# GLA gate math of four blocks in one batch, and a two-stage pipeline over the blocks

## The chip, the cores and the metric

The program runs on all 8 cores of one Trainium2 chip, each core on its own half of one of four sequences; the cores exchange nothing. The metric is the device time of the slowest core in microseconds. A core has five engines with a queue each, run in order: PE (matrix engine), ACT (ScalarE), DVE (VectorE), POOL (GpSimd) and SP (it only issues DMA transfers here; ACT and POOL issue some too).

## The reference

One decoder layer. Its middle is what matters here: gated linear attention (GLA) with 4 heads, key width 64, value width 128, in chunks of 64 (the kernel takes 128 rows at a time).

```python
log_a = log_sigmoid(g_lr @ gla_w_gate + gla_b_gate) / 16
b = cumsum(log_a)                    # within a chunk
q_dec, k_inv, k_end = q*exp(b), k*exp(-b), k*exp(b_last - b)
a_intra = where(tril, q_dec @ k_inv.T, 0)
o = a_intra @ v + q_dec @ state      # state of the chunks before
state = exp(b_last) * state + k_end.T @ v
o = rms_norm_per_head(o) * gla_norm_g * silu(r)
```

Beside it stand stick-breaking attention over all earlier rows, an output projection, two layer norms and a convolutional GLU.

## The kernel before

A core walks through 4096 rows in 8 tiles of 512 rows, and each tile in 4 blocks of 128. Tiles 0 to 2 only build keys, values and the GLA state. Tile 3 also yields its last block (block 15, HALO_BLK), and tiles 4 to 7 are the core's own output rows. The phases of a tile are A (input projections), B (the GLA gate stage and recurrence), C (attention), D (output projection, norm), E and F (feed-forward). C of a tile is interleaved with E and F of the tile before.

The order of the work is the order in which the Python code issues it: a small scheduler (Sched) gives every instruction to its engine's list and adds semaphore waits from the buffer names that it reads and writes. S.barrier() makes every engine wait for the last instruction of every other engine and for the last transfer of every DMA ring, as far as it hasn't waited for them already. Tiles 0 to 3 run A, B, A, B ... without a barrier between; from tile 4 on there is one ahead of A and one behind B, none between them.

Phase A of a tile loads four blocks of x through SP, transposes them on PE, and 32 copies on DVE (with MODP) put them into HT; then weight slices (win_s) are loaded and multiplied. Phase B does per block, with matmul results in PSUM: the gate projection (LRA x WGA), Exp and Ln on ACT (EU, LL), cumulative sums by matmul (bb from CF's TRIS, bd from SUPS), Exp on ACT (EB, ENB, ED and the decay), products on DVE (KI, KE, QD). A full block, one whose output is wanted, then multiplies QD with KI, masks (AM), multiplies with GV and with the state S2B, and normalises (OC, SQ, SS4, with Ln and Exp on ACT). Every block ends with four updates of the state S2 and its copy to bf16, S2B.

Behind each block up to six jobs are taken from the list `deferred` (76 in all: 54 casts of weights w_in, w_gate and w_up on POOL's queue, then 22 w_down jobs). With six per block, casts fall behind all blocks of tiles 0 and 1 and block 0 of tile 2, and w_down jobs behind the other three blocks of tile 2 (18) and block 0 of tile 3 (4). A cast is issued as

```python
ld(WG_S[fc], src, ["S2B"], [("WG_S", fc)], q="pool")
```

where "S2B" is there to time it: it reads no data of S2B, but the scheduler takes it for a reader, so the next write of S2B waits for it. A w_down job loads a slice through ACT's queue, multiplies it on DVE (128x1024) and stores it through ACT's queue.

Of the kernel before, what the change touches and what calls it, by code (L numbers as in the profile page):

```python
# [147 lines left out]
def build_program(debug=None):  # L148
# [262 lines left out]
    EU = cv.take([P, 256], F32)  # L411
    LL = cv.take([P, 256], F32)
    EB = cv.take([P, 2, 128], F32)
    ENB = cv.take([P, 2, 128], F32)
    ED = cv.take([P, 256], F32)
    QD = cv.take([P, 2, 128], BF16)
    KI = cv.take([P, 2, 128], BF16)
    KE = cv.take([P, 256], BF16)
    AM = cv.take([P, 2, 2, 128], BF16)
    OC = cv.take([P, 2, 2, 128], F32)  # L420
# [91 lines left out]
    def phase_B(wt):  # L512
        for j in range(4):
            blk = 4 * wt + j
            full = blk >= HALO_BLK
# [4 lines left out]
            act(LL, EU, AF.Ln, ["EU"], ["LL"], bias=1.0)  # L520
            bb, bkb = nb()
            for g2 in range(2):
                mm(bb[:, g2 * 128:(g2 + 1) * 128], LL[:, g2 * 128:(g2 + 1) * 128], TRIS, True, True, ["LL", "CF"], [bkb])
            bd, bkd = nb()
            mm(bd[:, 0:256], SUPS, LL, True, True, ["LL", "CF"], [bkd])
            bb3 = bb[:, 0:256].rearrange("p (g t) -> p g t", g=2)
            if full:
                act(EB, bb3, AF.Exp, [bkb], ["EB"], bias=float(np.log(0.125)))
# [4 lines left out]
            vtt(KE, GK[:, j, :], ED, ALU.mult, [("GK", j), "ED"], ["KE"])
            if full:
                jq = j if wt >= 4 else 3
                vtt(QD, GQT[:, :, jc], EB, ALU.mult, ["GQT", "EB"], ["QD"])
# [23 lines left out]
                vtt(SQ, OC, OC, ALU.mult, ["OC"], ["SQ"])  # L560
                S.op("dve", lambda e: e.reduce_sum(out=STAT[:, 8:12], in_=SQ.rearrange("p r g t -> p (r g) t"), axis=AX.X),
                     ["SQ"], ["SS4"])
                vts(STAT[:, 8:12], STAT[:, 8:12], 1.0 / 128.0, RMS_EPS, ALU.mult, ALU.add, ["SS4"], ["SS4"])
                act(STAT[:, 8:12], STAT[:, 8:12], AF.Ln, ["SS4"], ["SS4"])
                act(STAT[:, 8:12], STAT[:, 8:12], AF.Exp, ["SS4"], ["SS4"], scale=-0.5)
# [441 lines left out]
```

How the kernel before makes its waits and increments, by code:

```python
    def replay(self, ename, h):  # L139
        for waits, fn, inc in self.eng[ename]["insts"]:
            for n, v in waits:
                h.wait_ge(self.sems[n], v)
            if fn is not None:
                ins = fn(h)
                ins.then_inc(self.sems[inc[0]], inc[1])
```

## Time and profile before

| what | value |
|---|---|
| median of 2 runs | 3617.41 us (3616.88 to 3617.94) |
| the profiled execution | 3618.8 us |
| its span on the slowest core | 3617.2 us (all cores 3592.3 to 3617.2) |
| PE, DVE, ACT, POOL busy | 61%, 44%, 42%, 8% of the span |
| mean granted clock of PE | 0.813 on that core |
| gate stages (B) of tiles 0, 1, 2, 3 | from 285.6, 392.9, 496.9, 687.1 us |
| gate stages (B) of tiles 4 to 7 | 48.7 to 48.9 us each |

All rows below come from that execution. The shares of busy time are means over phases with different limits; what an edit in phase B is worth is read from phase B: who waits for whom there, and what comes next.

### The profile page before, as it was taken

The page shows a single profiled execution, that of the slowest core. Times are in us where ns is not written, and L with a number is a line of the kernel's source. Part 1 is how long each engine was busy: PE and PEld are TensorE (multiplying, and loading weights), DVE is VectorE, ACT ScalarE, POOL GpSimd, SP SyncE. Part 2 cuts the span into 40 slices and gives each one's busy share as a digit, 9 for nine tenths or more (in the row PEclk, how much of TensorE's full clock was granted, in tenths as well). Part 3 has the DMA queues.
Part 4 walks back from the last instruction along what each step waited for, and adds up shares of the span by engine and source line. Part 5 has one row for each costly group of instructions (what it writes and reads, how often), then busy time and mean ns, then how long its engine had stood idle before and what let it go on. Part 6 is the DMA issues. An engine that isn't in the chain of part 4 may idle for free.

```text
span 3617.2 us, 45434 instructions; the slowest of 8 cores (3592.3 to 3617.2 us)
## 1 busy us (share of the span) xinstructions
PE 2196.7 (61%) x13060; PEld 1108.1 (31%) x13060; DVE 1585.8 (44%) x3629; ACT 1536.4 (42%) x2278; POOL 305.9 (8%) x270
## 2 busy tenths in 40 slices
PE   4923541564756637677673767777546777675663
PEld 0312321343422224333231433333224333332221
DVE  0033333332443364555336455533465455334792
ACT  0000000071169901688660058876401888775130
POOL 1002210000000000122000002200000111000150
PEclk9866775755879967899996879998867999998787
DMA  9439763303300022111442311124311111243222
GB/s 198 146 121 119 125 144 116 100 1 105 100 1 1 1 93 65 53 52 36 129 126 72 100 44 46 46 76 122 120 66 64 44 41 37 78 124 118 83 71 76
DMA packets 208100, 294.80 MB, mean 81 GB/s; under 512 B 92386, under 2 KB 92531, under 8 KB 207219
## 3 DMA queue, kind: packets, MB, share of 16 engines
q1 hardware_dynamic: 127460, 248.34, 22.1%
q0 software_dynamic: 74064, 26.25, 6.0%
q10 hardware_dynamic: 6336, 17.30, 1.5%
q8 instruction: 114, 1.87, 0.2%
q14 instruction: 126, 1.03, 0.1%
HBM read 293.45 MB, written 34.11 MB: 91 GB/s over the span
## 4 chain that ended last, share of the span: by engine, by line
PE 38%; DMA 20%; DVE 16%; ACT 12%; issue 12%; DVEq 1%; POOL 0%; ACTq 0%; SPq 0%; POOLq 0%
PE PP L246 37%; ACT ARENA L252 11%; DMA ARENA<-wd_s 9%; DVE ARENA L255 5%; DVE ARENA L259 5%; DMA wu_s<-w_ff_up 2%; DMA ARENA<-w_down 2%; DMA ARENA<-w_ada 2%; DMA ARENA<-win_s 2%; DVE ARENA L262 2%; DMA ARENA<-wout_s 1%; DVE ARENA L266 1%; DVE S L262 1%; DMA ARENA<-wg_s 1%; DMA ARENA<-w_out 1%
## 5 line engine op out<-in xcount | busy, mean ns | idle before, releaser
L246 PE MATMUL PP<-ARENA 128*128 128x512 bf16 (+4 forms) x5064 | 1028.7, 352 | 443.0 <-DMA ARENA<-wd_s 118.6
L252 ACT ACTIVATE ARENA<-PP 128x1024 f32<-128x1024 f32 (+3 forms) x1251 | 902.2, 744 | 585.2 <-PE PP L246 478.0
L246 PE MATMUL PP<-ARENA,KT 128*128 128x512 bf16 (+2 forms) x1920 | 609.7, 367 | 387.9 <-ACT ARENA L252 349.8
L252 ACT ACTIVATE ARENA<-ARENA 128x1024 bf16<-128x1024 f32 (+7 forms) x882 | 645.1, 733 | 406.6 <-DVE ARENA L725 157.2
L246 PEld LDWEIGHTS PP<-ARENA 128*128 128x128 bf16 (+2 forms) x5064 | 469.7, 102 | 896.8 <-issue 641.3
L255 DVE TENSOR_SCALAR STAT<-PP 128x4 f32<-128x4 f32 (+3 forms) x512 | 81.9, 160 | 734.3 <-PE PP L246 733.4
L246 PEld LDWEIGHTS PP<-ARENA,KT 128*128 128x128 bf16 x1920 | 180.5, 103 | 673.4 <-issue 576.6
L246 PE MATMUL PP<-ARENA,NEGUB 128*128 128x512 bf16 (+1 forms) x960 | 356.4, 371 | 0.0
L252 ACT ACT_TABLE_LOAD x12 | 15.4, 1283 | 785.2 <-PE PP L246 780.3
L259 POOL TENSOR_TENSOR ARENA<-ARENA 128x512 f32<-128x512 f32 (+1 forms) x176 | 220.2, 1251 | 1157.5 <-ACT ARENA L252 422.6
L266 DVE COPY ARENA<-PP 128x512 f32<-128x512 f32 (+5 forms) x249 | 139.8, 565 | 377.4 <-PE PP L246 332.8
L259 DVE TENSOR_TENSOR ARENA<-ARENA,STAT 128x256 f32<-128x256 f32 (+3 forms) x450 | 213.3, 474 | 67.7 <-ACT STAT L252 23.9
L249 PE MATMUL PP<-CF,ARENA 128*128 128x128 f32 x392 | 83.1, 394 | 242.3 <-DVE ARENA L255 118.5
L259 DVE TENSOR_TENSOR ARENA<-ARENA 128x256 bf16<-128x256 f32 (+3 forms) x205 | 137.8, 686 | 178.3 <-ACT STAT L252 83.3
L246 PEld LDWEIGHTS PP<-VA,ARENA 128*128 128x128 bf16 x3264 | 178.2, 102 | 101.6 <-issue 20.8
L246 PE MATMUL PP<-VA,ARENA 128*128 128x65 bf16 x3264 | 200.7, 199 | 9.8 <-DVE STAT L255 9.2
L255 DVE TENSOR_SCALAR ARENA<-PP,MODP 128x128 bf16<-128x128 f32 x392 | 157.5, 409 | 71.1 <-PE PP L249 28.0
L259 DVE TENSOR_TENSOR ARENA<-ARENA,PP 128x256 f32<-128x256 f32 (+2 forms) x416 | 168.9, 406 | 44.8 <-DVE ARENA L259 1.8
L262 DVE SCALAR_TENSOR_TENSOR ARENA<-ARENA,SMALL 128x512 f32<-128x512 f32 (+1 forms) x184 | 158.6, 862 | 52.3 <-DMA ARENA<-w_out 33.6
L246 PE MATMUL PP<-ARENA,NEGONESB 128*128 128x512 bf16 (+1 forms) x408 | 155.6, 381 | 0.0
L249 PEld LDWEIGHTS PP<-CF,ARENA 128*128 128x128 f32 x392 | 72.7, 211 | 254.1 <-issue 254.1
L246 PE MATMUL PP<-CF,ARENA 128*128 128x128 f32 (+1 forms) x224 | 53.5, 381 | 153.3 <-ACT ARENA L252 152.3
(65 smaller groups left out, 1262.6 us busy)
## 6 DMA issues: line engine op xcount, KB each, us to landing
ARENA<-wd_s SPq DMA_DIRECT2D x286, 256.0 KB, 2.7
ARENA<-wg_s SPq DMA_DIRECT2D x110, 256.0 KB, 2.6
ARENA<-win_s SPq DMA_DIRECT2D x50, 512.0 KB, 4.0
ARENA<-xw SPq DMA_DIRECT2D x49, 512.0 KB, 6.6
ARENA<-w_ada SPq DMA_DIRECT2D x12, 2048.0 KB, 12.8
ARENA<-wu_s SPq DMA_DIRECT2D x88, 256.0 KB, 2.6
ARENA<-win_s SPq DMA_DIRECT2D x78, 256.0 KB, 3.9
ARENA<-w_down ACTq DMA_DIRECT2D x22, 512.0 KB, 3.6
```

Source lines behind the costliest of these rows:

```text
L246: return S.op("pe", lambda e: e.matmul(out, lhsT=lhsT, rhs=rhs, start=start, stop=stop), reads, writes)
L249: return S.op("pe", lambda e: e.transpose(out=out, in_=in_, identity=ident), reads, writes)
L252: return S.op("act", lambda e: e.activation(out=out, in_=in_, func=func, bias=bias, scale=scale), reads, writes)
L255: return S.op(eng, lambda e: e.tensor_scalar(out=out, in0=in0, scalar1=s1, scalar2=s2, op0=op0, op1=op1), reads, writes)
L259: return S.op(eng, lambda e: e.tensor_tensor(out=out, in0=in0, in1=in1, op=op), reads, writes)
L262: return S.op(eng, lambda e: e.scalar_tensor_tensor(out=out, in0=in0, scalar=scalar, in1=in1, op0=op0, op1=op1), reads, writes)
L266: return S.op(eng, lambda e: e.tensor_copy(out=out, in_=in_), reads, writes)
```

## The change

Phase B computes the gates of the four blocks of a tile together: four LRA matmuls, one Exp and one Ln over 1024 columns, eight and four cumulative-sum matmuls, one Exp each for ENB4, EB4 (only where an output is wanted), DEC4 and ED4, and one product each for KI4, KE4 and QD4. The rest of a block is split into pre(j) (scores, mask, the block's contribution kv to the state) and post(j) (output, state update, norm, then the six deferred jobs), issued in the order pre(0), pre(1), post(0), pre(2), post(1), pre(3), post(2), post(3). In post(j) the state update stands ahead of the norm. The buffers of the gates are four times as large, and lie where phase A has its x, HT and weight slices; so an S.barrier() is added at the head of phase A and at the head of phase B. The matmul results of phase B go round all eight PSUM banks.

```diff
+    baseA = cv.off
     XBs = [cv.take([P, D], F32) for _ in range(4)]
     HT = cv.take([P, 8, 512], BF16)
...
+    cv.off = baseA
+    LL4 = cv.take([P, 4, 256], F32)
+    EB4 = cv.take([P, 2, 512], F32)
...
     def phase_A(wt):
+        S.barrier()
...
     def phase_B(wt):
+        S.barrier()
+        PU4, PB4, PD4 = PP[0], PP[1], PP[2]
+        for j in range(4):
+            mm(PU4[:, j * 256:(j + 1) * 256], LRA[0:33, j * 128:(j + 1) * 128], WGA[0:33, :], True, True,
+               ["LRA", "WGA"], [("PB", j // 2)])
+        act(LLf, PU4[:, :], AF.Exp, [("PB", 0), ("PB", 1)], ["LL4"], scale=-1.0)
+        act(LLf, LLf, AF.Ln, ["LL4"], ["LL4"], bias=1.0)
...
+        act(ENB4, pb3, AF.Exp, pbk, ["ENB4"], scale=-1.0)
+        if anyfull:
+            act(EB4, pb3, AF.Exp, pbk, ["EB4"], bias=float(np.log(0.125)))
...
+        act(ED4.rearrange("p j f -> p (j f)"), PD4[:, :], AF.Exp, [("PB", 4), ("PB", 5)], ["ED4"])
+        vtt(KI4, GKT, ENB4, ALU.mult, ["GKT", "ENB4"], ["KI4"])
+        vtt(KE4, GK, ED4, ALU.mult, [("GK", j) for j in range(4)] + ["ED4"], ["KE4"])
...
+            for h in range(4):
+                g2, r0 = h // 2, (h % 2) * 64
+                vstt(S2[r0:r0 + 64, g2, :], S2[r0:r0 + 64, g2, :], DEC4[r0:r0 + 64, g2, j:j + 1],
+                     bk_[r0:r0 + 64, h * 128:(h + 1) * 128], ALU.mult, ALU.add, ["S2", "DEC4", bkk], ["S2"])
+            vcopy(S2B[:], S2[:], ["S2"], ["S2B"])
...
             for _ in range(6):
                 if deferred:
                     deferred.pop(0)()
+        cs = {0: pre(0)}
+        for j in range(4):
+            if j + 1 < 4:
+                cs[j + 1] = pre(j + 1)
+            post(j, cs.pop(j))
```

What stands in the queue of DVE in phase B of tile 0 (S2B is the bf16 state, S the state, CAST its copy), from the end of phase A to the start of the next phase A (MODP):

```order
 L255 TENSOR_SCALAR ARENA<-PP,SMALL 128x256 x8
-L259 TENSOR_TENSOR ARENA<-ARENA 128x256 x2
-L262 SCALAR_TENSOR_TENSOR S<-S,STAT,PP 64x128 x4
-L266 CAST S2B<-S 128x256
-L259 TENSOR_TENSOR ARENA<-ARENA 128x256 x2
-L262 SCALAR_TENSOR_TENSOR S<-S,STAT,PP 64x128 x4
-L266 CAST S2B<-S 128x256
+L259 TENSOR_TENSOR ARENA<-ARENA 128x1024 x2
+L262 SCALAR_TENSOR_TENSOR S<-S,ARENA,PP 64x128 x4
+L266 CAST S2B<-S 128x256
+L262 SCALAR_TENSOR_TENSOR S<-S,ARENA,PP 64x128 x4
```

The products of all four blocks (KI4, KE4) now stand in front of the first state update, and between the writes of S2B nothing but updates is left.

The same queue with the semaphores that each instruction waits for, at the head of phase A of tile 1, before (d_pool are the eight rings of POOL's transfers):

```order
L266 CAST S2B<-S 128x256 [waits s_dve,d_pool5,d_pool6,d_pool7,d_pool0,d_pool1,d_pool2]
L262 SCALAR_TENSOR_TENSOR S<-S,STAT,PP 64x128 [waits s_dve,s_pe]
L262 SCALAR_TENSOR_TENSOR S<-S,STAT,PP 64x128 [waits s_dve] x3
L266 CAST S2B<-S 128x256 [waits s_dve,d_pool3,d_pool4,d_pool5,d_pool6,d_pool7,d_pool0]
L255 TENSOR_SCALAR ARENA<-PP,MODP 128x128 [waits s_pe]
```

The same place of DVE's queue now:

```order
L266 CAST S2B<-S 128x256 [waits s_dve,d_pool5,d_pool6,d_pool7,d_pool0,d_pool1,d_pool2]
L262 SCALAR_TENSOR_TENSOR S<-S,ARENA,PP 64x128 [waits s_dve,s_pe]
L262 SCALAR_TENSOR_TENSOR S<-S,ARENA,PP 64x128 [waits s_dve] x3
L266 CAST S2B<-S 128x256 [waits s_dve,d_pool3,d_pool4,d_pool5,d_pool6,d_pool7,d_pool0]
L255 TENSOR_SCALAR ARENA<-PP,MODP 128x128 [waits d_pool1,d_pool2,d_pool3,d_pool4,d_pool5,d_pool6,s_pe]
```

The first copy of phase A has taken on six waits for rings of POOL, those of the casts behind block 3.

The queue of SP at the same place, x loads (xw) of tile 1, before:

```order
L272 DMA ARENA<-win_s 128x2x1024 [waits d_sp0,s_pe]
L272 DMA ARENA<-xw 128x1024 [waits d_sp3]
L272 DMA ARENA<-xw 128x1024 [waits d_sp4]
L272 DMA ARENA<-xw 128x1024 [waits d_sp5]
L272 DMA ARENA<-xw 128x1024 [waits d_sp6]
L272 DMA ARENA<-win_s 128x1024 [waits d_sp10]
```

The same place of SP's queue now:

```order
L272 DMA ARENA<-win_s 128x2x1024 [waits d_sp0,s_pe]
L272 DMA ARENA<-xw 128x1024 [waits s_pe,s_dve,d_sp1,d_sp2,d_sp3,d_sp4,d_sp5,d_sp6,d_sp10,d_sp11,d_sp12,d_sp13,s_act,d_pool0,d_pool1,d_pool2,d_pool3,d_pool4,d_pool5,d_pool6,d_pool7]
L272 DMA ARENA<-xw 128x1024 x3
L272 DMA ARENA<-win_s 128x1024 x4
L272 DMA ARENA<-win_s 128x1024 [waits d_sp7,s_pe]
```

The first x load of a tile waited for an earlier transfer of its own ring; it now waits for PE, DVE, ACT and all eight rings of POOL.

## Rows read from the trace of the kernel before

**Rows 1.** Chain that ended last, 285 to 650: start us, us, what.

```profile
299.51 11.69 DMA win_s<-w_in
...
331.14 11.08 DMA wu_s<-w_ff_up
```

**Rows 2.** Windows, tiles 0, 1, 4: us; PE PEld DVE ACT POOL busy; PEclk, DMA, GB/s.

```profile
285.60:342.60 57.00, 19.99 (x77) 13.93 (x76) 10.23 (x29) 7.81 (x21) 15.45 (x18) 0.55 0.98 110
392.90:446.80 53.90, 18.08 (x77) 12.42 (x76) 10.19 (x29) 6.46 (x20) 15.45 (x18) 0.61 1.00 111
976.30:1025.00 48.70, 22.37 (x97) 11.92 (x96) 29.35 (x72) 10.68 (x34) 0.00 (x0) 0.55 0.00 1
```

**Rows 3.** Timeline, DVE, tile 0: start us, us, what [idle before <-releaser].

```profile
294.68 0.29 DVE L266 CAST S2B<-S 128x256 bf16<-128x256 f32 x1
...
311.29 0.29 DVE L266 CAST S2B<-S 128x256 bf16<-128x256 f32 x1 [10.60 <-DMA win_s<-w_in]
...
342.31 0.29 DVE L266 CAST S2B<-S 128x256 bf16<-128x256 f32 x1 [12.28 <-DMA wu_s<-w_ff_up]
342.64 15.90 DVE L255 TENSOR_SCALAR ARENA<-PP,MODP 128x128 bf16<-128x128 f32 x32
```

**Rows 4.** Timeline, all engines, first block of tile 1.

```profile
392.93 0.70 PE L246 MATMUL PP<-WGA,LRA 33*128 33x256 f32 x2
393.18 0.48 DVE L255 TENSOR_SCALAR ARENA<-PP,SMALL 128x256 bf16<-128x256 f32 x1 [0.39 <-PE PP L246]
393.78 0.38 ACT L252 ACTIVATE ARENA<-PP 128x256 f32<-128x256 f32 x1 [75.92 <-PE PP L246]
...
394.92 0.68 PE L246 MATMUL PP<-CF,ARENA 128*128 128x128 f32 x4 [1.29 <-ACT ARENA L252]
...
396.13 0.39 ACT L252 ACTIVATE ARENA<-PP 128x256 f32<-128x256 f32 x1
...
397.50 1.22 PE L246 MATMUL PP<-WGA,LRA 33*128 33x256 f32 x2
...
399.89 0.29 DVE L266 CAST S2B<-S 128x256 bf16<-128x256 f32 x1 [0.52 <-DVE S L262]
```

**Rows 5.** Timeline, ACT: a pass over 1024 columns in phase C.

```profile
2798.35 1.02 ACT L252 ACTIVATE ARENA<-PP 128x1024 f32<-128x1024 f32 x1 [5.22 <-PE PP L246]
```

**Rows 6.** Timeline, DVE, tile 2: products of the w_down jobs.

```profile
520.90 1.22 DVE L259 TENSOR_TENSOR ARENA<-ARENA 128x1024 bf16<-128x1024 f32 x1
...
548.87 1.22 DVE L259 TENSOR_TENSOR ARENA<-ARENA 128x1024 bf16<-128x1024 f32 x1 [4.35 <-DMA ARENA<-w_down]
...
557.71 1.23 DVE L259 TENSOR_TENSOR ARENA<-ARENA 128x1024 bf16<-128x1024 f32 x1
```

**Rows 7.** DMA issues at 327 to 332 and 343 to 348.5: median us to landing.

```profile
wu_s<-w_ff_up POOLq DMA_DIRECT2D x3, 256.0 KB, 9.2
...
wu_s<-w_ff_up POOLq DMA_DIRECT2D x3, 256.0 KB, 8.7
```

**Rows 8.** Timeline, SP and DVE: start of phase A of tile 5, behind a barrier.

```profile
1343.67 1.74 SPq L272 DMA_DIRECT2D ARENA<-xw  x4
...
1348.78 1.45 DVE L255 TENSOR_SCALAR ARENA<-PP,MODP 128x128 bf16<-128x128 f32 x3 [5.54 <-PE PP L249]
```

**Rows 9.** DMA issues over the span: the stores of the w_down jobs.

```profile
wd_s<-ARENA ACTq DMA_DIRECT2D x22, 256.0 KB, 2.1
```

**Rows 10.** Timeline, ACT's queue and DVE, gate stage of tile 3.

```profile
692.55 0.34 ACTq L272 DMA_DIRECT2D ARENA<-w_down  x1
...
741.09 0.29 DVE L266 CAST S2B<-S 128x256 bf16<-128x256 f32 x1
```

**Rows 11.** Timeline, DVE: a full block of tile 4.

```profile
1004.62 0.76 DVE L259 TENSOR_TENSOR ARENA<-PP,CF 128x256 bf16<-128x256 f32 x2 [0.62 <-PE PP L246]
1006.66 0.95 DVE L266 COPY ARENA<-PP 128x256 f32<-128x256 f32 x2 [1.28 <-PE PP L246]
...
1013.85 0.42 DVE L259 TENSOR_TENSOR ARENA<-ARENA 128x256 bf16<-128x256 f32 x1
```

More of the change, by code:

```diff
@@ L410, in build_program @@
     SR = cv.take([P, 4, 512], F32)
[L411 to L420, printed above, removed]
+    baseA = cv.off
+    XBs = [cv.take([P, D], F32) for _ in range(4)]
+    HT = cv.take([P, 8, 512], BF16)
+    RA = [cv.take([P, 8, 128], BF16) for _ in range(4)]
+    RB = [cv.take([P, 2, 8, 128], BF16) for _ in range(2)]
+    endA = cv.off
+    cv.off = baseA
+    LL4 = cv.take([P, 4, 256], F32)
+    EB4 = cv.take([P, 2, 512], F32)
+    ENB4 = cv.take([P, 2, 512], F32)
+    ED4 = cv.take([P, 4, 256], F32)
+    DEC4 = cv.take([P, 2, 4], F32)
+    QD4 = cv.take([P, 2, 512], BF16)
+    KI4 = cv.take([P, 2, 512], BF16)
+    KE4 = cv.take([P, 4, 256], BF16)
+    AMs = [cv.take([P, 2, 2, 128], BF16) for _ in range(2)]
+    OCs = [cv.take([P, 2, 2, 128], F32) for _ in range(2)]
     SQ = cv.take([P, 2, 2, 128], F32)
+    SS4s = [cv.take([P, 4], F32) for _ in range(2)]
     endAB = cv.off
@@ L512, in phase_B @@
     def phase_B(wt):
+        S.barrier()
+        fulls = [4 * wt + j >= HALO_BLK for j in range(4)]
+        anyfull = any(fulls)
+        PU4, PB4, PD4 = PP[0], PP[1], PP[2]
         for j in range(4):
-            blk = 4 * wt + j
-            full = blk >= HALO_BLK
-            jc = slice(j * 128, (j + 1) * 128)
-            bu, bku = nb()
-            mm(bu[:, 0:256], LRA[0:33, jc], WGA[0:33, :], True, True, ["LRA", "WGA"], [bku])
-            act(EU, bu[:, 0:256], AF.Exp, [bku], ["EU"], scale=-1.0)
@@ L520, in phase_B @@
[L520 to L528, printed above, removed]
@@ new lines, in phase_B @@
+        LLf = LL4.rearrange("p j f -> p (j f)")
+        act(LLf, PU4[:, :], AF.Exp, [("PB", 0), ("PB", 1)], ["LL4"], scale=-1.0)
+        act(LLf, LLf, AF.Ln, ["LL4"], ["LL4"], bias=1.0)
+        for g2 in range(2):
+            for j in range(4):
+                mm(PB4[:, g2 * 512 + j * 128:g2 * 512 + (j + 1) * 128], LL4[:, j, g2 * 128:(g2 + 1) * 128], TRIS,
+                   True, True, ["LL4", "CF"], [("PB", 2 + g2)])
+        for j in range(4):
+            mm(PD4[:, j * 256:(j + 1) * 256], SUPS, LL4[:, j, :], True, True, ["LL4", "CF"], [("PB", 4 + j // 2)])
@@ L538, in phase_B, with pre @@
+        vtt(KE4, GK, ED4, ALU.mult, [("GK", j) for j in range(4)] + ["ED4"], ["KE4"])
+        if anyfull:
+            q0 = 0 if wt >= 4 else 384
+            vtt(QD4[:, :, q0:512], GQT[:, :, q0:512], EB4[:, :, q0:512], ALU.mult, ["GQT", "EB4"], ["QD4"])
+        def pre(j):
+            jc = slice(j * 128, (j + 1) * 128)
+            c = {}
+            if fulls[j]:
+                bas = [nb("all"), nb("all")]
                 for h in range(4):
@@ L560, in phase_B @@
[L560 to L565, printed above, removed]
+                    vcopy(OC[:, par], bo[:, 0:256].rearrange("p (g t) -> p g t", g=2), [bko], [ock])
@@ L584, in phase_B @@
                     deferred.pop(0)()
+        cs = {0: pre(0)}
+        for j in range(4):
+            if j + 1 < 4:
+                cs[j + 1] = pre(j + 1)
+            post(j, cs.pop(j))
     def phase_C(wt):
```

70 lines of the change are left out of this document (37 added, 33 removed).

## The prediction

> **What bounds the kernel now.** The place of the change is eight stretches, one per tile of 512 rows: the GLA gate stage phase_B. I first read the chain that ended last over tiles 0 to 2. Its longest pieces there are transfers: in the gate stage of tile 0 the chain runs through the casts of weights that `deferred` puts on POOL's queue, 11.7 and 11.1 us at a time [rows 1]. The windows say why: in the gate stages of tiles 0 and 1 the 16 DMA engines are 98 and 100% busy, while PE is busy for 35 and 34% of the time and DVE and ACT for less than a fifth [rows 2]. VectorE's order in time shows how the transfers get into the chain [rows 3]. The copy to S2B of block 1 sits idle for 10.6 us until a cast lands. The casts of a block name S2B as something they read, so the next block's write of S2B waits until all six have landed. S2B is written at 294.68, 311.29 and 342.31 (block 3): 16.6 us for the first burst of six casts, 15.5 for each of the other two. The fourth burst delays nobody: VectorE starts on the next tile's inputs at 342.64, and the burst runs beside phase A.
>
> From tile 4 on there are no casts (DMA share 0.00) and the stage takes 48.7 us for four blocks with VectorE busy for 29.35 of it [rows 2]. That stage is a chain through the engines, with VectorE carrying the most.
>
> **The change, part by part.** *Gate math of four blocks at once.* Before, block 0 of tile 1 goes from its first gate matmul to the write of S2B in 6.96 us (392.93 to 399.89), since only one block's gates must be ready [rows 4]. Now all four blocks' gates come first. Step by step, from the last matmul of phase A:
> - The new barrier between A and B makes PE wait for VectorE's last copy, which ends at 393.66, 0.73 us after PE went on [rows 4]; I take 0.9 us, with 0.3 to 1.6 as ends.
> - Four LRA matmuls instead of one: the first takes 0.70 us, the next one 1.22 at 397.50 [rows 4], with the clock down, so 2.8 us or, with the clock down for all, 4.9.
> - Exp and Ln on 1024 columns. One such ACT pass takes 1.02 us [rows 5], so both with their hand-overs 2.3 us; for 256 columns the two and their hand-overs took 1.14 (393.78 to 394.92) [rows 4].
> - The cumulative sums PB4 and PD4: one block took 1.21 us from its first matmul to ED's start (394.92 to 396.13) [rows 4]. Four are 4.8 at that rate and, by the ratio of the two LRA matmuls, 8.4 with the clock down. The mean granted clock over such stages is 0.55 to 0.61 [rows 2], that is at the lower of its two levels (1.2 of 2.4 GHz) for most of them, and PE now idles for the 2.3 us of ACT (3.6 with a table load) ahead of these matmuls and is then dense. I take 6.0.
> - From ED to S2B 3.76 us as before [rows 4], plus 0.6 for ED4 (1.02 for 0.39) and 0.8 for KE4 (a 1024-column product takes 1.22 [rows 6]; for one of 256 I estimate a third).
>
> Sum 0.9 + 2.8 + 2.3 + 6.0 + 3.8 + 1.4 = 17.2 us, against 6.96: the first S2B of a tile comes 10.2 us later. In tile 0 it was 9.1 us (a table load, which stays, and the clock already low) and becomes 18.5: 9.4 later. With the clock up throughout and the short barrier it is 1.8 us less; with it low throughout 5.3 more.
>
> The Trainium skill, "VectorE: DVE Perf Modes", in its section on the TRN2 errata, says that VectorE and ScalarE pay a fixed extra latency per instruction and advises tiles of at least 512 elements. The trace agrees (four ACT passes of 0.38 [rows 4] are 1.5, one of four times the columns 1.02); by that rule alone the batch would gain some 2 us per tile. What it leaves out is that one block's passes are ready sooner than four blocks' are.
>
> *The barrier at the head of phase A.* This is the dear part. S.barrier() waits for every DMA ring, so phase A of tile 1 can't issue its x loads until the fourth burst of casts has landed, nor prefetch them during phase B as SP did. The fourth burst: 15.5 us like the others, less half a microsecond since casts issued in it landed in a median of 8.7 us against 9.2 [rows 7], so 15.0 after the last S2B. Then 0.5 us for the barrier to open, and from the first x load to VectorE's first work 5.1 us after an existing barrier (1343.67 to 1348.78) [rows 8]. Before, VectorE went on 0.3 us after S2B [rows 3]. So 15.0 + 0.5 + 5.1 - 0.3 = 20.3 us, paid in full: PE and VectorE have nothing else. The three earlier bursts keep their length and only start later, as their engines are full already. Phase A itself keeps its time, since its first weight loads are issued right behind the x loads and have VectorE's 32 copies (15.9 us in a row [rows 3]) to land in.
>
> Tile 0: 9.4 + 20.3 = **29.7 us**. Tile 1: 10.2 + 20.3 = **30.5 us**.
>
> *Tile 2* has one burst of casts and then 18 w_down jobs (ACT queue loads, VectorE multiplies, ACT queue stores). Products follow each other every 5.6 us (520.90 to 548.87 is five steps), but 8.8 us where the next block's gates come between (548.87 to 557.71), twice [rows 6]. With ACT's gate work done beforehand these two become 5.6: 6.5 us gained. The barrier then waits for the last store, 2.1 us [rows 9], then 0.5 + 5.1 as above: 7.8. Sum 10.2 - 6.5 + 7.8 = **11.5 us**.
>
> *Tile 3* has four of these jobs after block 0, and a barrier behind it already. The first load now goes out some 8 us later than at 692.55, and its product waits for S2B, in all 10 us later. From the end of the four (4 x 5.6 after 692.55, so 715) to the last S2B at 741.4 [rows 10] there were 26.4 us; now VectorE does two bare state updates of 2.1 us, one mask of 0.8 and one full block of 7.2 (below): 12.2. So 10 - 14.2 = **-4 us**, with -5.5 and +1 as ends.
>
> *Tiles 4 to 7, the pipelined recurrence.* Per full block VectorE did: mask AM 0.76 from 1004.62, a wait of 1.28 for PE, then from 1006.66 to 1013.85 its norm, output and state update, 7.19 us with ACT's round trip in it [rows 11]. KI, KE, QD and the waits for PE leave the block. What stays is 0.76 + 7.19 = 7.95 us, since VectorE runs in order and still sits through ACT's Ln and Exp. Ahead of it stands the gate stage: 0.9 + 2.8 + 1.3 (table load, as before) + 2.3 + 6.0 to ED4, then 1.0, 1.2 for KE4, 1.2 for QD4 and 0.7 to the first mask: 17.4. 17.4 + 4 x 7.95 + 0.1 = 49.3 against 48.7 [rows 2]: 0.6 each, **2.4 us** in four, with -5 to +20 as ends from the clock. What the pipeline saves per block, the batch costs in front.
>
> Sum: 29.7 + 30.5 + 11.5 - 4 + 2.4 = 70.1 us. The profiled execution took 3618.8 us (span 3617.2 and 1.6 around it), so 3688.9; it lies 1.4 above the median of the runs, so **3688 us**, 1.9% slower. A measurement of this kernel tells about 2% from no change, and that line is 3690.
>
> **Rivals.**
> *The bursts shrink (not slower).* If casts were held up by what now moves away, the nine bursts that count (four, four and one) would need b instead of 15.5 us; at b = 7.7 the whole loss is gone and the time is 3617. For it: nothing else loads in the gate stage any more. Against: the DMA engines are full in these windows [rows 2], and a burst beside a busy VectorE lands like one beside an idle one [rows 7]. The skill's "SBUF — State Buffer", section "Who interferes with whom", lets VectorE keep POOL from writing descriptors, by which the fourth burst, now alone, should be shorter; the 8.7 against 9.2 runs the other way.
> *The clock stays low in the gate stage.* Then 4.6 us more in each of eight tiles: 3725. For it: the means of 0.55 to 0.61 [rows 2]. Against: tile 1's first LRA matmul, right after a dense phase A, still takes the 0.70 us of the upper level [rows 4]. "TensorE: Matmul & The Clock Gate" of the skill, Part 1, lets an idle PE fall back to half clock, which is this case.
> *The clock stays up*: 1.2 us less in each, 3678.
> *No overlap.* If PE's queue holds post(j) behind pre(j+1), which waits for a bank, the period stays near 10.96 us, 3 us more in 16 blocks: 3736. Against: the banks' last readers come first in VectorE's order.
>
> **How the numbers follow.** Forecast 0.66, with some 10 us to either side, so somewhat less than half of it (0.30) over the 2% line; bursts shrink 0.04, clock low 0.12, clock up 0.14, no overlap 0.04. Slower by over 2%: 0.30 + 0.12 + 0.04 = 0.46. Within 2%: 0.36 + 0.14 + 0.02 = 0.52. Faster 0.02. The range takes in the clock-up case with shorter hand-overs (70 - 18, so 3670) and half of the clock-low case: 3670 to 3715.
>
> **What would show it.** In the profile after: three waits of about 10 to 13 us of S2B for casts in tiles 0 and 1 as before, then a gap of about 20 us in VectorE between the last S2B and the next tile's first work; x loads issued only after the casts' landing; the first S2B some 17 us into the stage; a period near 8 us in full blocks and gate stages of 49 us in tiles 4 to 7. If these stages fall under 45 us, or the gap under 12, I am wrong on the size; a gap near zero means the barrier doesn't wait for the casts.

## The result, and the profile after

The changed kernel takes 3708.22 us (median of 12 runs, 3687.06 to 3767.97), the kernel before 3621.64 us (median of 10 runs beside them). The ratio is **1.0211, 95% interval [1.0184, 1.0239]**: 2.1% slower. The prediction was 3688 us against 3617.41, a ratio of 1.0195, with 3670 to 3715 as its range. In some runs one die had a lower granted clock than the other; the ratio leaves such runs out, so it isn't the quotient of the two medians, and the rows of after below are those of core 5, on the undisturbed die of the profiled execution (span 3685.7 us against 3617.2 on core 5 of before). That the kernel is slower is clear; the interval has the prediction's 2% line inside it, so whether the loss is over that line isn't.

From the first gate matmul of a tile to the first work of the phase behind it, read from the two timelines:

| stage | before, us | after, us | predicted difference | measured difference |
|---|---|---|---|---|
| tile 0 | 57.0 | 86.1 | +29.7 | +29.1 |
| tile 1 | 53.9 | 85.0 | +30.5 | +31.1 |
| tile 2 | 126.9 | 141.6 | +11.5 | +14.7 |
| tile 3 | 55.8 | 50.5 | -4 | -5.3 |
| tiles 4 to 7 | 195.5 | 193.1 | +2.4 | -2.4 |
| sum | 489.1 | 556.3 | +70.1 | +67.2 |

The predicted figures hold 0.9 us per tile for the barrier ahead of the first gate matmul, which the stages as cut here leave out (PE's idle time there is 0.81 us in tile 1, in a row below). The two spans differ by 68.5 us, nearly the sum of the stages. Part of that is chance: what lies ahead of tile 0's stage was 8.0 us shorter after, on a start that lies anywhere from 275.6 to 287.3 us on the eight cores of the two executions, and everything else was 9.3 us longer. On cores 4 to 7 the eight stages grew by 64.9 to 75.9 us.

Timeline of VectorE in the stage of tile 0 after (start us, us, what, idle before and its releaser), against [rows 3]:

```profile
294.37 0.29 DVE L266 CAST S2B<-S 128x256 bf16<-128x256 f32 x1
...
307.77 0.29 DVE L266 CAST S2B<-S 128x256 bf16<-128x256 f32 x1 [11.24 <-DMA win_s<-w_in]
...
324.01 0.29 DVE L266 CAST S2B<-S 128x256 bf16<-128x256 f32 x1 [14.07 <-DMA wu_s<-w_ff_up]
...
340.49 0.29 DVE L266 CAST S2B<-S 128x256 bf16<-128x256 f32 x1 [14.32 <-DMA wu_s<-w_ff_up]
363.76 2.48 DVE L255 TENSOR_SCALAR ARENA<-PP,MODP 128x128 bf16<-128x128 f32 x5 [22.97 <-PE PP L249]
```

The three waits for casts are about as long as before: 13.4, 16.2 and 16.5 us from one write of S2B to the next, against 16.6, 15.2 and 15.8. New is the last line: where VectorE went on at once, it is idle for 22.97 us. The row names PE as the releaser, which had itself just got its data. All engines at the same place in tile 1 show what it waited for:

```profile
476.30 0.29 DVE L266 CAST S2B<-S 128x256 bf16<-128x256 f32 x1 [13.56 <-DMA wu_s<-w_ff_up]
477.21 0.83 POOL L272 DMA_DIRECT2D wg_s<-w_ff_gate  x1 [10.58 <-DVE S2B L266]
...
492.95 1.93 SPq L272 DMA_DIRECT2D ARENA<-xw  x4
...
498.64 2.70 PE L249 MATMUL PP<-CF,ARENA 128*128 128x128 f32 x10 [68.51 <-DMA ARENA<-xw]
499.84 1.45 DVE L255 TENSOR_SCALAR ARENA<-PP,MODP 128x128 bf16<-128x128 f32 x3 [23.24 <-PE PP L249]
```

S2B is written, the fourth burst goes out, SP issues nothing for 16.7 us, and only then come the x loads, PE's transposes and VectorE's copies. Windows of after, for the stage of tile 0, the gap in it, and the stage of tile 4 (columns as in [rows 2]):

```profile
277.65:363.76 86.11, 11.01 (x54) 9.57 (x55) 9.16 (x23) 5.48 (x6) 20.59 (x24) 0.54 0.86 88
...
340.80:363.70 22.90, 1.14 (x6) 1.17 (x7) 0.00 (x0) 0.00 (x0) 5.14 (x6) 0.50 1.00 121
1042.64:1091.05 48.41, 17.25 (x96) 11.53 (x97) 28.45 (x63) 8.04 (x15) 0.00 (x0) 0.60 0.00 1
```

In the gap PE works for 1.14 us, POOL issues the casts (5.14), and VectorE and ACT do nothing, while the DMA engines are busy throughout. Over the stage of tile 0 the busy time of VectorE has fallen from 10.23 to 9.16 us and that of ACT from 7.81 to 5.48 [rows 2], and the stage is 29 us longer all the same.

How the first write of S2B came later, all engines in tile 1, against [rows 4], and then windows of three stretches in tile 0, of which the granted clock (PEclk) matters: LRA, ACT's passes, the cumulative sums:

```profile
414.88 1.96 PE L246 MATMUL PP<-WGA,LRA 33*128 33x256 f32 x8 [0.81 <-DVE ARENA L255]
417.00 1.02 ACT L252 ACTIVATE ARENA<-PP 128x1024 f32<-128x1024 f32 x1 [126.58 <-PE PP L246]
418.11 1.06 ACT L252 ACTIVATE ARENA<-ARENA 128x1024 f32<-128x1024 f32 x1
...
419.31 3.75 PE L246 MATMUL PP<-CF,ARENA 128*128 128x128 f32 x16 [2.47 <-ACT ARENA L252]
...
425.65 1.02 ACT L252 ACTIVATE ARENA<-PP 128x1024 f32<-128x1024 f32 x1 [1.41 <-PE PP L246]
426.78 1.22 DVE L259 TENSOR_TENSOR ARENA<-ARENA 128x1024 bf16<-128x1024 f32 x1 [1.27 <-ACT ARENA L252]
...
430.75 0.29 DVE L266 CAST S2B<-S 128x256 bf16<-128x256 f32 x1
```

```profile
277.65:279.70 2.05, 1.96 (x8) 1.38 (x8) 0.00 (x0) 0.01 (x1) 0.00 (x0) 1.00 0.01 4
279.70:283.30 3.60, 0.00 (x0) 0.03 (x1) 0.00 (x0) 3.35 (x3) 0.00 (x0) 0.70 0.00 0
283.30:289.40 6.10, 5.99 (x24) 5.30 (x24) 1.12 (x1) 1.10 (x3) 0.00 (x0) 0.62 0.01 4
```

The first S2B stands 15.87 us into the stage instead of 6.96. In these rows of tile 0 the clock is at its upper level (2.4 GHz) through the LRA matmuls (1.00), falls while PE idles for ACT's passes (0.70 over the stretch) and is a mixture of both levels in the cumulative sums (0.62), which take 6.1 us.

Full blocks of tile 4, VectorE, against [rows 11]:

```profile
1061.52 0.29 DVE L266 CAST S2B<-S 128x256 bf16<-128x256 f32 x1 [0.17 <-DVE S L262]
...
1068.06 1.69 DVE L262 SCALAR_TENSOR_TENSOR S<-S,ARENA,PP 64x128 f32<-64x128 f32 x4
1069.92 0.29 DVE L266 CAST S2B<-S 128x256 bf16<-128x256 f32 x1 [0.17 <-DVE S L262]
...
1077.95 0.29 DVE L266 CAST S2B<-S 128x256 bf16<-128x256 f32 x1 [0.17 <-DVE S L262]
```

The period (from one write of S2B to the next) is 8.4 and 8.0 us (10.96 before), but the first S2B is 18.9 us into the stage, which starts at 1042.64 (15.4 before), and the stage ends 5.7 us behind the last one instead of 0.5, since the norm now follows the state update.

### The profile page after: what moved, and what is told of

Same layout as the page of the kernel before. It is cut to its first block, busy times and chain, and to the rows that moved or that the text cites. A ratio compares the mean times of both kernels' runs of the same rounds, so it can differ in the third digit from the quotient of the medians.

```text
span 3740.3 us, 45233 instructions; the slowest of 8 cores (3680.0 to 3740.3 us)
## 1 busy us (share of the span) xinstructions
PE 2313.7 (62%) x13060; PEld 1155.5 (31%) x13060; DVE 1575.1 (42%) x3569; ACT 1524.4 (41%) x2146; POOL 309.3 (8%) x270
## 4 chain that ended last, share of the span: by engine, by line
PE 42%; DMA 21%; DVE 16%; ACT 10%; issue 10%; DVEq 1%; POOL 1%; ACTq 0%; SPq 0%; POOLq 0%
PE PP L246 41%; ACT ARENA L252 10%; DMA ARENA<-wd_s 9%; DVE ARENA L255 5%; DVE ARENA L259 4%; DMA wu_s<-w_ff_up 2%; DMA ARENA<-w_down 2%; DVE ARENA L262 2%; DMA ARENA<-w_ada 2%; DMA ARENA<-win_s 1%; DMA ARENA<-wout_s 1%; DVE ARENA L266 1%; PE PP L249 1%; DVE S L262 1%; DMA ARENA<-wg_s 1%
## 5 line engine op out<-in xcount | busy, mean ns | idle before, releaser
L246 PE MATMUL PP<-ARENA 128*128 128x512 bf16 (+4 forms) x5064 | 1102.6, 372 | 408.9 <-DMA ARENA<-wd_s 105.7
L252 ACT ACTIVATE ARENA<-PP 128x1024 bf16<-128x1024 f32 (+9 forms) x1175 | 894.7, 782 | 564.1 <-PE PP L246 557.8
L246 PE MATMUL PP<-ARENA,KT 128*128 128x512 bf16 (+2 forms) x1920 | 651.3, 393 | 334.6 <-ACT ARENA L252 282.1
L246 PEld LDWEIGHTS PP<-ARENA 128*128 128x128 bf16 (+2 forms) x5064 | 489.4, 106 | 889.1 <-issue 736.0
L252 ACT ACT_TABLE_LOAD x12 | 15.4, 1283 | 915.5 <-PE PP L246 910.3
L246 PE MATMUL PP<-ARENA,NEGUB 128*128 128x512 bf16 (+1 forms) x960 | 381.8, 398 | 0.0
L259 DVE TENSOR_TENSOR ARENA<-ARENA 128x512 f32<-128x512 f32 (+3 forms) x162 | 142.8, 884 | 243.8 <-ACT ARENA L252 145.7
L246 PEld LDWEIGHTS PP<-VA,ARENA 128*128 128x128 bf16 x3264 | 188.3, 105 | 115.7 <-issue 81.0
L259 DVE TENSOR_TENSOR ARENA<-ARENA,STAT 128x256 f32<-128x256 f32 (+3 forms) x433 | 196.9, 455 | 56.6 <-ACT STAT L252 12.0
L259 DVE TENSOR_TENSOR ARENA<-ARENA,PP 128x256 f32<-128x256 f32 (+2 forms) x416 | 168.8, 406 | 43.4 <-DVE ARENA L259 0.2
L246 PE MATMUL PP<-ARENA,NEGONESB 128*128 128x512 bf16 (+1 forms) x408 | 167.1, 410 | 0.0
L246 PEld LDWEIGHTS PP<-ARENA,NEGUB 128*128 128x128 bf16 x960 | 103.1, 107 | 77.3 <-issue 53.6
```

Of the source, the lines that this page charges most:

```text
L246: return S.op("pe", lambda e: e.matmul(out, lhsT=lhsT, rhs=rhs, start=start, stop=stop), reads, writes)
L252: return S.op("act", lambda e: e.activation(out=out, in_=in_, func=func, bias=bias, scale=scale), reads, writes)
L259: return S.op(eng, lambda e: e.tensor_tensor(out=out, in0=in0, in1=in1, op=op), reads, writes)
```

## The experiments

Ratios are to the kernel before, run beside each; rows and stages are those of core 5 unless another is named.

**The barriers alone.** The kernel before, with the two barriers and nothing else:

```diff
         halo = wt == 3
+        S.barrier()
...
     def phase_B(wt):
+        S.barrier()
```

> The kernel before with nothing but the two barriers added, at the head of phase A and of phase B. Theory W (the prediction's): the barrier at A's head costs 20 us in tiles 0 and 1 each and 8 us in tile 2, the one at B's head 0.8 us in each of eight tiles; 48 + 6 = 54 us, ratio to before 1.015, and VectorE shows gaps of about 20 us between the last S2B of tiles 0 and 1 and the next phase A. Theory G (the loss sits in the batched gates; what a barrier waits for would be waited for anyway): under 10 us, ratio under 1.003.

Measured: 1.0171 [1.0141, 1.0201], most of the 1.0211. SP and VectorE at the end of tile 0's stage:

```profile
345.32 0.29 DVE L266 CAST S2B<-S 128x256 bf16<-128x256 f32 x1 [12.56 <-DMA wu_s<-w_ff_up]
...
362.17 1.77 SPq L272 DMA_DIRECT2D ARENA<-xw  x4
...
367.08 0.93 DVE L255 TENSOR_SCALAR ARENA<-PP,MODP 128x128 bf16<-128x128 f32 x2 [21.47 <-PE PP L249]
```

The gap is there without any batch or pipeline.

**The barriers without POOL's rings.** The changed kernel, whose two new barriers wait for everything but the eight rings of POOL's transfers:

```diff
-        S.barrier()
+        S.barrier(skip=("pool",))
```

> The changed kernel, with barriers at A's and B's head that wait for everything but POOL's DMA rings (the casts go from DRAM to DRAM and touch nothing that phase A or B has). Theory W: the wait for the fourth burst, 15 us, goes in tiles 0 and 1, the cold start of phase A of 5.6 us stays: 30 us less than the changed kernel, ratio to before 1.013. Theory G: no difference, ratio 1.021.

Measured: 1.0113 [1.0093, 1.0133]. SP and VectorE behind the last S2B of tile 0 (at 354.26):

```profile
354.64 1.77 SPq L274 DMA_DIRECT2D ARENA<-xw  x4
...
359.99 0.93 DVE L257 TENSOR_SCALAR ARENA<-PP,MODP 128x128 bf16<-128x128 f32 x2 [5.43 <-PE PP L251]
```

The x loads go out 0.4 us behind S2B, and the gap is 5.43 us instead of 22.97. So about half of the whole loss (1.0211 to 1.0113) is one kind of wait: a barrier that holds the next tile's loads until the casts have landed. What is left of the gap is the x loads themselves, 5.35 us from their issue to VectorE's first work.

**No barriers.** The changed kernel, with room of its own for the gates instead of phase A's (ED4 shares with LL4, OC with ENB4, SQ with EB4), so that neither barrier is needed:

```diff
-    cv.off = baseA
     LL4 = cv.take([P, 4, 256], F32)
...
-    ED4 = cv.take([P, 4, 256], F32)
+    ED4 = LL4
...
-        S.barrier()
```

> The changed kernel without the two barriers: the batch of gates has room of its own (ED4 takes LL4's place, OC takes ENB4's, SQ takes EB4's, so that it fits), and phase A of the next tile can load ahead again. Theory W: only the later first S2B stays in tiles 0 and 1 (9.4 and 10.2 us), 3.7 us in tile 2, 4 us gained in tile 3 and nothing in tiles 4 to 7: 19 us over before, ratio 1.005. Theory G: within 10 us of the changed kernel, ratio 1.018 to 1.021.

Measured: 1.0071 [1.0034, 1.0109]. VectorE goes on at once behind the last S2B of tile 0:

```profile
351.93 0.29 DVE L266 CAST S2B<-S 128x256 bf16<-128x256 f32 x1 [13.95 <-DMA wu_s<-w_ff_up]
352.26 1.96 DVE L255 TENSOR_SCALAR ARENA<-PP,MODP 128x128 bf16<-128x128 f32 x4
```

Its stages of tiles 0 and 1 take 65.0 and 64.5 us, 8.0 and 10.6 more than before: the later first block by itself. The barriers' part alone (1.0171) and the rest alone (1.0071) add up to 1.024, which agrees with 1.0211 within the intervals.

**The batch without the order of the pipeline.** As the last one, but with pre(j) directly ahead of post(j):

```diff
-        cs = {0: pre(0)}
         for j in range(4):
-            if j + 1 < 4:
-                cs[j + 1] = pre(j + 1)
-            post(j, cs.pop(j))
+            post(j, pre(j))
```

> The kernel after without its two barriers (gates in room of their own), and with pre(j) issued directly ahead of post(j), so that only the batch is left and the order of the pipeline is undone. Theory Q (with the gates in front, PE's queue runs ahead of VectorE by itself; the order adds next to nothing): the period in full blocks 8.0 to 8.6 us, stages of tiles 4 to 7 48 to 51 us, ratio 1.007 to 1.010. Rival P (the order is what hides PE's scores and state products): period near 10 to 11 us, stages of 57 to 60 us, ratio 1.018 to 1.021.

Measured: 1.005 [1.0029, 1.0072], slightly under theory Q's figure and far from rival P's; period and stages are theory Q's. Two writes of S2B in tile 4:

```profile
1022.59 0.29 DVE L266 CAST S2B<-S 128x256 bf16<-128x256 f32 x1 [0.17 <-PE PP L246]
...
1030.62 0.29 DVE L266 CAST S2B<-S 128x256 bf16<-128x256 f32 x1 [0.17 <-PE PP L246]
```

The period is 8.03 us with the order undone, and the stages of tiles 4 to 7 take 47.9 to 49.1 us as with it. Once the gates stand in front, PE's queue runs ahead of VectorE without being told to; the order of the software pipeline adds nothing here that can be seen.

**The order without the batch, gates two blocks ahead.** The kernel before, with pre and post, per-block gates and no barrier; the order is gates(0), gates(1), pre(0), then for each block gates(j+2), pre(j+1), post(j). In this kernel the PSUM bank with a full block's kv is written again before the state update reads it (block 0's by its own output, block 1's by the kv of block 2), so its values differ, and the update also waits for those matmuls: 0.55 us for block 0 of tile 4. Tiles 0 to 2 have no full blocks and are not touched by this.

> The kernel before with the pipeline but without the batch and without the barriers: the gates of one block at a time, two blocks ahead, in small buffers (KI, KE, AM twice, QD three times); pre and post as in the changed kernel. Theory W: the batch's 17 us in front is what eats the pipeline's gain, so without it a full block takes 9.1 us (7.95 and 1.15 for KI, KE, QD) behind a start of some 8 us: 44 us for 48.8, 5 us less in each of four tiles, 6.5 us less in tile 2 and some 8 in tile 3: 33 us under before, ratio 0.991. Theory G': the pipeline itself hardly overlaps anything, since VectorE runs in order: ratio 1.000.

Measured: 1.0104 [1.006, 1.0147], a miss of both numbers. VectorE in tile 4, whose stage starts at 1002.81:

```profile
1012.68 0.75 DVE L259 TENSOR_TENSOR ARENA<-PP,CF 128x256 bf16<-128x256 f32 x2
1017.00 0.42 DVE L259 TENSOR_TENSOR ARENA<-ARENA 128x256 bf16<-128x256 f32 x1 [3.58 <-ACT STAT L252]
...
1021.38 0.29 DVE L266 CAST S2B<-S 128x256 bf16<-128x256 f32 x1
...
1031.88 0.29 DVE L266 CAST S2B<-S 128x256 bf16<-128x256 f32 x1 [0.17 <-DVE S L262]
```

The mask of block 0 is done at 1013.4, but in VectorE's queue the products of block 2's gates stand ahead of block 0's state update, and wait 3.58 us for ACT. So the first S2B is 18.6 us into the stage, as late as with the batch; in tile 0 it is at 17.2 (9.1 before). What makes the first block late is not the batch as such but work of later blocks that is queued ahead of it; the next run tests this from the other side.

**Gates one block ahead, in the round trip.** From this I formed a further theory (L below): keep block 0 first, and put the next block's gates where VectorE waits for ACT anyway. As in the changed kernel, the state update stands ahead of the norm; KI, KE and AM are there twice, QD three times.

```diff
+            if j + 1 < 4:
+                gates(j + 1)
+            bk_, bkk = c["kv"]
...
                 act(STAT[:, 8:12], STAT[:, 8:12], AF.Exp, ["SS4"], ["SS4"], scale=-0.5)
+                if j + 1 < 4:
+                    gates_v(j + 1)
...
+        gates(0)
+        gates_v(0)
+        for j in range(4):
+            post(j, pre(j))
```

> The kernel before, no batch and no barriers, with another order: the state update stands ahead of the norm, the matmuls and ACT passes of block j+1's gates stand behind block j's output matmuls, and its three products on VectorE stand in the round trip of block j's norm to ACT. Theory L (what the batch loses is the late first block; gates one block ahead keep it early): first S2B of tiles 4 to 7 9 to 11 us into the stage instead of 15.4, period 8 to 8.6 us, stages of 40 to 42 us, ratio 0.988 to 0.992. Rival A (ACT works in order, so the norm waits behind the next block's Exp and Ln with their table loads): period 10 to 11 us, stages of 47 to 50 us, ratio 0.998 to 1.002. Tiles 0 to 2 as before in both, as the bursts bound them.

Measured: 0.992 [0.9893, 0.9948], by theory L, though it put the period, and with it the stages, too short. VectorE in tile 4, whose stage starts at 968.10:

```profile
977.09 0.29 DVE L266 CAST S2B<-S 128x256 bf16<-128x256 f32 x1 [0.17 <-PE PP L246]
...
980.06 0.17 DVE L255 TENSOR_SCALAR STAT<-STAT 128x4 f32<-128x4 f32 x1
981.15 1.28 DVE L259 TENSOR_TENSOR ARENA<-ARENA 128x256 bf16<-128x256 f32 x3 [0.92 <-ACT STAT L252]
982.35 0.68 DVE L259 TENSOR_TENSOR ARENA<-ARENA,STAT 128x512 f32<-128x512 f32 x1
...
986.54 0.29 DVE L266 CAST S2B<-S 128x256 bf16<-128x256 f32 x1 [0.17 <-PE PP L246]
```

The first S2B is 9.0 us into the stage, the period 9.4 us instead of 8.0 to 8.6. ACT is still at the next block's gates when the norm's sum reaches it, so VectorE waits 0.92 us for them first, and its three products (1.28 us) lengthen the block rather than fill a wait. The stages take 43.1 to 43.5 us, 5 to 6 less than in the kernel before.

**Casts that are no readers of S2B.** The kernel before, with casts that wait for the write of S2B as they did, but aren't waited for by the next one (`after` waits like `reads`, and isn't noted down as a reader; the same in the lines of the other two kinds of cast):

```diff
-            ld(WG_S[fc], src, ["S2B"], [("WG_S", fc)], q="pool")
+            ld(WG_S[fc], src, (), [("WG_S", fc)], q="pool", after=["S2B"])
```

> The kernel before, with one edit: a cast still waits until S2B has been written, but it is no longer listed as a reader of S2B, so the next write of S2B doesn't wait for the casts. Theory F (the false reader is what holds the gate stages of tiles 0 and 1; the bursts fit beside phase A as well): the writes of S2B of tiles 0 and 1 follow each other every 7 us instead of 15.5, the two stages take 28 us instead of 57 and 54, tile 2 loses 9 us, and phase A of the next tile gets some of it back, since its own loads now meet casts: 30 to 65 us less, ratio 0.987. Rival D (the DMA engines are full in any case, so phase A gets longer by what the stages get shorter): ratio 0.998 to 1.002, phase A of tiles 1 and 2 some 75 us instead of 50.

Measured: 0.9894 [0.9869, 0.992]. Windows of the stages and phases A of tiles 0 to 2 (stage 0, A of 1, stage 1, A of 2), and A of tile 1 in the kernel before:

```profile
289.22:317.15 27.93, 16.90 (x61) 11.10 (x61) 10.61 (x29) 7.81 (x21) 9.35 (x11) 0.55 0.58 52
317.15:378.31 61.16, 38.39 (x238) 25.41 (x237) 26.63 (x58) 0.00 (x0) 10.86 (x13) 0.81 1.23 169
378.31:403.46 25.15, 15.68 (x63) 10.61 (x63) 11.18 (x30) 6.46 (x20) 10.20 (x12) 0.62 0.76 97
403.46:466.56 63.10, 39.11 (x237) 25.06 (x235) 26.61 (x58) 0.00 (x0) 10.02 (x12) 0.83 1.17 161
```

```profile
342.64:392.93 50.29, 33.56 (x220) 21.95 (x221) 26.66 (x58) 0.00 (x0) 5.14 (x6) 0.79 0.65 133
```

The stages fall to 27.9 and 25.2 us, by 58 in all, and the two phases A grow by 11 and 13 us: 34 of the 38 us that the ratio gives. Theory F's mechanism and its 28 us stand; rival D's is there too, with two fifths of the price it would need (24 of 58 us).

**The same edit, with the barriers.** The changed kernel whole, with casts that are no readers of S2B.

> The kernel after with both barriers, and with casts that wait for the write of S2B but are no readers of it. Theory B (the barrier keeps all four bursts of a tile inside its gate stage, whatever S2B waits for): S2B is written every 2 to 3 us in tiles 0 and 1, but the gap on VectorE behind the last of them grows from 23 to 55 to 75 us, the stages stay at 80 to 86 us, ratio 1.017 to 1.021. Rival (the readers and the barrier cost separately, so that taking the readers away is worth the same 38 us here as in the kernel before): ratio 1.010.

Measured: 1.012 [1.0084, 1.0155], which lies below theory B's figure and near the rival's. The stages speak for B: 85.5 and 82.5 us in tiles 0 and 1, against 86.1 and 85.0. VectorE in tile 0:

```profile
295.96 0.29 DVE L266 CAST S2B<-S 128x256 bf16<-128x256 f32 x1
...
303.61 0.49 DVE L266 CAST S2B<-S 128x256 bf16<-128x256 f32 x1
365.15 0.92 DVE L255 TENSOR_SCALAR ARENA<-PP,MODP 128x128 bf16<-128x128 f32 x2 [61.05 <-PE PP L249]
```

All four S2B are written in 7.7 us, and what the waits gave back the barrier takes: a gap of 61.05 us. The stages of tiles 0 to 2 are 10 us shorter in all (7 of it in tile 2), the span of core 5 is 12 us shorter, 0.3%. The other 0.6% between the two ratios I can't place; the kernel before took 3648.74 us beside this one and 3621.64 beside the other, so part of it may be the chip.

**The batch without barriers and readers.**

> The kernel after without its two barriers (gates in room of their own), and with casts that are no readers of S2B, as in the run beside it. By theory F the loss of the batch in tiles 0 and 1 (the first write of S2B 10 us later) was hidden behind nothing and stays, but the waits for bursts go: stages of tiles 0 and 1 near 25 us, ratio 0.985 to 0.995. By rival D nothing is gained against the same kernel with its readers, 1.005 to 1.009.

Measured: 0.9884 [0.9851, 0.9917], against 1.0071 with the readers. Stages of 24.8 and 23.3 us in tiles 0 and 1, with the first S2B still at 15.9 and 15.1. It is even with the kernel before plus the same edit (0.9894): freed of barriers and readers, batch and pipeline cost nothing and gain nothing that these intervals could show.

**Both gains together.** The interleaved order and the casts that are no readers:

> The kernel before with the two edits that each made it faster: gates one block ahead with the products in the norm's round trip, and casts that are no readers of S2B. If the two work in different places (tiles 4 to 7 and tiles 0 to 2), the gains add: 0.992 and 0.9894 give 0.981. If the first one's gain is lost where casts and loads already fill the DMA engines, 0.983 to 0.989.

Measured: 0.9817 [0.9767, 0.9867]; the gains add (0.992 x 0.9894 = 0.9815), as they lie in different tiles: stages of 28.2 and 25.6 us in tiles 0 and 1, of 43.4 to 44.0 in tiles 4 to 7.

**And the w_down loads one job ahead.**

```diff
+    def ld_wd(fc):
+        ld(WO32[fc % 2], w_down[fc * 128:(fc + 1) * 128, :], (), [("WO32", fc % 2)], q="act")
...
-            ld(WO32[s], w_down[fc * 128:(fc + 1) * 128, :], (), [("WO32", s)], q="act")
+            if fc == 0:
+                ld_wd(0)
+            if fc + 1 < NFC:
+                ld_wd(fc + 1)
             vtt(WOB[s], WO32[s], G2B, ALU.mult, [("WO32", s), "G2B"], [("WOB", s)])
```

> The kernel of the run beside it, with the w_down load of a job issued one job ahead, so that ACT's queue no longer loads, waits for the product and stores in turn. If the 5.6 us of a job are the sum of load, product and store, a job falls to 2.5 to 3.5 us, 22 jobs give 45 to 65 us, ratio 0.963 to 0.969. Rival: the casts still running in tile 2 slow these loads, or phase A of tile 3 waits for something else; then under 20 us, 0.976 to 0.981.

Measured: 3529.99 us, **0.9669 [0.9624, 0.9714]**. Products of the last block of tile 2:

```profile
532.70 1.22 DVE L259 TENSOR_TENSOR ARENA<-ARENA 128x1024 bf16<-128x1024 f32 x1
...
549.21 1.23 DVE L259 TENSOR_TENSOR ARENA<-ARENA 128x1024 bf16<-128x1024 f32 x1 [2.15 <-DMA ARENA<-w_down]
```

Five steps in 16.5 us, 3.3 us each instead of 5.6 [rows 6]; the stage of tile 2 takes 83.0 us, that of tile 3 45.1. This version is 3.3% faster than the kernel before, and by the two ratios (1 - 0.9669/1.0211) about 5% faster than the changed one.

## Why the prediction was right, step by step

**What bounds the stage.** That the bursts set the length of the stages in tiles 0 and 1 was right, and is shown by taking their hold away (57 and 54 us to 28 and 25). One reading in it was too strong. I took the DMA engines at 98 and 100% in [rows 2] as full, and leant on that twice: for the earlier bursts keeping their length, and against the rival of shrinking bursts. A busy share near 1 doesn't show it. In the run without the false readers phase A moves 169 and 161 GB/s with casts beside its loads for all but its last 5 and 10 us, where a stage of casts alone showed a share of 0.98 at 110 (the view adds up the time of all packets, so its share can pass 1). Two stages and two phases A take 177.3 us there instead of 211.3, so both kinds of transfer at once finish sooner than one after the other. The forecast wasn't hurt by it, because the change doesn't overlap them. The Trainium skill, "Perfetto Trace Analysis", section "Identifying the Most-Contended Engine", says not to judge DMA by its busy share but by the bytes moved; this case agrees, with 0.98 at 110 GB/s [rows 2] and 1.23 at 169.

**The barrier at the head of phase A** was the dear part, as predicted: 20.3 us each in tiles 0 and 1, measured 22.9 and 23.2 (from 340.49 to 363.76, and from 476.30 to 499.84, less the 0.33 of before). The burst and the opening were sized right, 15.5 us against 15.8 (the x loads of tile 1 go out at 356.30) and 16.7. The term that was mis-sized is the x loads: 5.1 us from their issue to VectorE's first work, measured 7.5 and 6.9. That is this core in this execution: the other three cores of its die took 5.1 to 6.8 us, and with the barriers alone core 5 took 4.9 and 5.0 (362.17 to 367.08 above). So 5.1 was the low end of what such loads take, not a wrong step. The run without POOL's rings and the one with the barriers alone show the mechanism from both sides.

**The first S2B.** Counted from the first gate matmul, the sum without its 0.9 us for the barrier was 16.3 us, and 17.6 with tile 0's table load; measured 15.9 and 16.7. LRA came to 2.1 us (2.8 taken), the cumulative sums to 6.1 and 6.3 from their first matmul to ED4 (6.0 taken, between 4.8 and 8.4), and so the clock was between its levels there, as taken. The saving in passes that the prediction set beside this was read from passes that read PSUM; the Ln passes, which read SBUF, show it too: 1.06 us for 1024 columns (at 418.11 above), against 0.42 for each 256 before.

**The other bursts keep their length**, or nearly: 46.1 and 45.6 us for three, against 47.6 and 46.6. In tile 0 the first S2B (by 0.9 us) and the bursts (by 1.5) came out below their terms, and the barrier at A's head (by 2.6) above its own. That the stage agrees within 1 us is therefore partly luck. Other cores show the scatter: on cores 4 to 7 the stage of tile 0 grew by 29.1 to 41.4 us and that of tile 1 by 28.9 to 34.0. The largest is core 6, whose three bursts in tile 0 took 56.5 us instead of 46.7, for a reason that no run shows.

**Tile 2** came 3 us dearer than the 11.5 on core 5 (on cores 4 to 7 it grew by 10.5 to 14.6). The two steps at a block's border did fall from 8.8 us, to 5.8 and 5.6. But the steps within the first two blocks grew to 6.1 and 5.9 us from 5.6, some 4 us over ten steps, which I had no term for. Part of it is scatter between cores, on which a step of the first block took 5.5 to 6.0 us already before; the rest stays open. (The three terms of the barrier there, 2.1 + 0.5 + 5.1, make 7.7, not 7.8.) Products after, at the ends of two blocks and the head of the next:

```profile
583.34 1.22 DVE L259 TENSOR_TENSOR ARENA<-ARENA 128x1024 bf16<-128x1024 f32 x1
...
614.03 1.23 DVE L259 TENSOR_TENSOR ARENA<-ARENA 128x1024 bf16<-128x1024 f32 x1 [4.91 <-DMA ARENA<-w_down]
...
619.81 1.23 DVE L259 TENSOR_TENSOR ARENA<-ARENA 128x1024 bf16<-128x1024 f32 x1 [2.42 <-DMA ARENA<-w_down]
```

**Tiles 3 to 7.** Tile 3 -5.3 for -4; the period 8.0 to 8.4 for 7.95; the stages 47.8 to 49.0 us for 49.3. What the period lost, the late first block and the norm behind the last state update took. "What the pipeline saves per block, the batch costs in front" holds as a sum, but the order of the pipeline saves nothing (8.03 us without it). VectorE's rows say where the 2.9 us of a period went. The products of a block (here those ahead of the mask in [rows 11], in the kernel before) leave it:

```profile
1002.89 1.11 DVE L259 TENSOR_TENSOR ARENA<-ARENA 128x256 bf16<-128x256 f32 x3
```

With them goes the wait of 0.62 us for the scores [rows 11]: both by the batch. The wait of 1.28 us for the output matmuls [rows 11] goes because the state update (1.69 us at 1068.06 above) now stands at that place; that is the move of the update ahead of the norm, which no run tried by itself. And the cost in front was no law: with the gates one block ahead the stages take 43 us.

**The rivals.** The bursts don't shrink. The fourth, now alone, took 15.8 us to the opening of the barrier in tile 0 and 16.7 in tile 1, and in tile 0 its casts landed in medians of 8.8 and 9.5 us, against 7.9 and 8.7 beside VectorE's copies in the kernel before. The rule of the Trainium skill's "SBUF — State Buffer" weighed in the prediction, by which it should be shorter without VectorE beside it, isn't borne out here. The clock fell between its two levels, between the two clock rivals. No overlap is out by the period.

## What to carry to other kernels

A barrier that waits for every ring costs what is in flight on the slowest of them, so look at what was issued last before it, even by a queue that has nothing to do with the buffers that the barrier protects; room of its own for the new buffers removed the barrier here, and with it two thirds of the loss. A batch trades fewer instructions against a later first result: in a recurrence the first block pays for all, and the run with the gates two blocks ahead shows the same for later blocks' work that stands ahead of it in an engine's queue. Where a stage is bound by a transfer, first ask whether the wait carries data: the casts' entry as a reader of S2B carried none, and dropping it (0.9894) was worth about as much as the best order of the gates found here (0.992).

## What the hardware showed that was not expected

How long the x loads behind a barrier take scatters more than [rows 8] alone lets one see. Behind the fourth burst (tile 1's loads) core 5 moved 159 GB/s in the 8 us around them, and they landed in a median of 6.8 us; at the start of tile 5 in the kernel before [rows 8] it was 299 GB/s in 6.4 us, and 5.0. The casts just ahead aren't the reason by themselves. Behind the same bursts, the run with the barriers alone has anything from 4.9 to 7.2 us between issue and VectorE's first work on its eight cores; behind the barrier of tile 2, where no casts are left, the changed kernel has 4.9 to 7.2 too. Whether it comes from the cores that load at the same moment wasn't tried.

The casts move 1.57 MB written in 6240 packets per burst, about 252 B each, and keep the engines' busy share at 0.98 to 1.00 with 110 to 121 GB/s moved, in [rows 2] and in the gap above. The Trainium skill, "DMA: Bandwidth & Descriptors", section "Specifications", wants at least 512 B per transfer for full rate; the low rate agrees, though no run here changes the size of the packets.
